# Cross attention of a two-block model: tile 0's softmax taken in halves of heads ahead of tile 1, first expert part's split moved behind

## The diff under test

- PE signals the scores of a tile in two halves of two heads, and the turned shares of tile 0 after four of its eight turns too. The order of PE's instructions is the same.
- DVE takes the largest values by halves. Its order becomes: the halves of tile 0, the copy of tile 1's turned queries (ACT's before), tile 0's four shares, the first half of tile 1, the two half copies of tile 0's turned shares, the second half of tile 1, tile 1's four shares.
- ACT's exponentials wait for a half, and the value products of tile 0 for half a copy.
- The first expert part's split comes on ACT after tile 1's turned shares and on DVE after `low(0)` and the split of the router weights (`wrl`).
- The load of the last norm's gain on GpSimd waits for the second half of tile 1's scores, which is the same point as before.

```diff
--- before.py
+++ after.py
@@ -940,18 +940,18 @@
             mm.then_inc(*c.pe.up("q0"))
 
     def turn_q(t):
-
         pe.wait_ge(*c.s.at(f"q{t}"))
         for j in range(4):
             mm = pe.transpose(bank(4 + t, 128, 128 * j), k.qrow[:, t, 128 * j:128 * j + 128], k.ident)
         mm.then_inc(*c.pe.up(f"qt{t}"))
 
     def cross_scores(t):
-        pe.wait_ge(*(c.s if t else c.v).at(f"qt{t}"))
+        pe.wait_ge(*c.v.at(f"qt{t}"))
         for h in range(4):
             mm = pe.matmul(PS[:, 1024 + 2048 * t + 256 * h:1280 + 2048 * t + 256 * h],
                            lhsT=k.qcT[:, h, 128 * t:128 * t + 128], rhs=k.kcT[:, h, :], start=True, stop=True)
-        mm.then_inc(*c.pe.up(f"sc{t}"))
+            if h % 2:
+                mm.then_inc(*c.pe.up(f"sc{t}.{h // 2}"))
 
     def turn_p(t):
         for n in range(8):
@@ -959,11 +959,16 @@
                 pe.wait_ge(*c.v.at(f"p{t}.{n // 2 + 1}"))
             o = 1024 + 2048 * t + 128 * n
             mm = pe.transpose(PS[:, o:o + 128], k.Lc[:, t, n // 2, 128 * (n % 2):128 * (n % 2) + 128], k.ident)
+            if n == 3:
+                mm.then_inc(*c.pe.up(f"ph{t}"))
         mm.then_inc(*c.pe.up(f"pt{t}"))
 
     def cross_values(t):
-        pe.wait_ge(*(c.s if t else c.v).at(f"pT{t}"))
         for h in range(4):
+            if t:
+                pe.wait_ge(*c.s.at("pT1"))
+            elif h % 2 == 0:
+                pe.wait_ge(*c.v.at(f"pT0.{h // 2}"))
             for j in range(2):
                 mm = pe.matmul(bank(t, 128, 128 * h), lhsT=k.vc[:, j, 128 * h:128 * h + 128],
                                rhs=k.pcT[:, t, 2 * h + j, :], start=j == 0, stop=j == 1)
@@ -1242,14 +1247,15 @@
     v.wait_ge(*c.g.at("rs1"))
     v.tensor_scalar(k.r128, k.rstd, 128 ** -0.5, None, ALU.mult).then_inc(*c.v.up("r128"))
 
-    def largest(t):
-        m4 = k.mx[:, 4 * t:4 * t + 4]
-        v.wait_ge(*c.pe.at(f"sc{t}"))
-        v.tensor_reduce(m4, PS[:, 1024 + 2048 * t:2048 + 2048 * t].rearrange("p (h s) -> p h s", h=4), AX.X,
-                        ALU.max).then_inc(*c.v.up(f"mx{t}"))
+    def largest(t, x):
+
+        m2, p = k.mx[:, 4 * t + 2 * x:4 * t + 2 * x + 2], f"{t}.{x}"
+        v.wait_ge(*c.pe.at("sc" + p))
+        v.tensor_reduce(m2, bank(2 + 4 * t + x).rearrange("p (h s) -> p h s", h=2), AX.X, ALU.max).then_inc(
+            *c.v.up("mx" + p))
         v.wait_ge(*c.v.at("r128"))
-        v.wait_ge(*c.v.at(f"mx{t}"))
-        v.tensor_scalar(m4, m4, k.r128[:, t:t + 1], -1.0, ALU.mult, ALU.mult).then_inc(*c.v.up(f"nm{t}"))
+        v.wait_ge(*c.v.at("mx" + p))
+        v.tensor_scalar(m2, m2, k.r128[:, t:t + 1], -1.0, ALU.mult, ALU.mult).then_inc(*c.v.up("nm" + p))
 
     def share(t, h):
         d = k.dn[:, 8 + 4 * t + h:9 + 4 * t + h]
@@ -1264,23 +1270,30 @@
         v.tensor_tensor(l, bank(t).rearrange("p (h s) -> p h s", h=4), h.bitcast(F32), ALU.subtract).then_inc(
             *c.v.up(f"ol{t}"))
 
-    v.wait_ge(*c.pe.at("qt0"))
-    v.tensor_copy(k.qcT[:, :, 0:128], bank(4).rearrange("p (h s) -> p h s", h=4)).then_inc(*c.v.up("qt0"))
+    def turned_q(t):
+        v.wait_ge(*c.pe.at(f"qt{t}"))
+        v.tensor_copy(k.qcT[:, :, 128 * t:128 * t + 128], bank(4 + t).rearrange("p (h s) -> p h s", h=4)).then_inc(
+            *c.v.up(f"qt{t}"))
+
+    turned_q(0)
     split_lo(v, k, k.after[i])
-    largest(0)
-    share(0, 0)
-    largest(1)
-    for h in range(1, 4):
+    largest(0, 0)
+    largest(0, 1)
+    turned_q(1)
+    for h in range(4):
         share(0, h)
-    share(1, 0)
-    v.wait_ge(*c.pe.at("pt0"))
-    v.tensor_copy(k.pcT[:, 0].rearrange("p a b -> p (a b)"), PS[:, 1024:2048]).then_inc(*c.v.up("pT0"))
-    for h in range(1, 4):
+    largest(1, 0)
+    for x in T:
+        v.wait_ge(*c.pe.at(("ph0", "pt0")[x]))
+        v.tensor_copy(k.pcT[:, 0, 4 * x:4 * x + 4].rearrange("p a b -> p (a b)"), bank(2 + x)).then_inc(
+            *c.v.up(f"pT0.{x}"))
+    largest(1, 1)
+    for h in range(4):
         share(1, h)
-    split_lo(v, k, k.after[i + 1])
+    low(0)
     v.wait_ge(*k.moe.s.at("wrh"))
     v.tensor_tensor(k.wrp[1], k.wr, k.wrp[0].bitcast(F32), ALU.subtract).then_inc(*k.moe.v.up("wrl"))
-    low(0)
+    split_lo(v, k, k.after[i + 1])
     low(1)
     i = k.at["co"]
 
@@ -1427,16 +1440,14 @@
     s.wait_ge(*k.d["wr"].at("wre"))
     s.activation(k.wrp[0], k.wr, ACT.Copy).then_inc(*k.moe.s.up("wrh"))
     row(1)
-    s.wait_ge(*c.pe.at("qt1"))
-    s.activation(k.qcT[:, :, 128:256], bank(5).rearrange("p (h s) -> p h s", h=4), ACT.Copy).then_inc(*c.s.up("qt1"))
-    for t in T:
-        s.wait_ge(*c.v.at(f"nm{t}"))
+    for t in T:
         for h in range(4):
+            if h % 2 == 0:
+                s.wait_ge(*c.v.at(f"nm{t}.{h // 2}"))
             o = 1024 + 2048 * t + 256 * h
             s.activation(k.Lc[:, t, h, :], PS[:, o:o + 256], ACT.Exp, bias=k.mx[:, 4 * t + h:4 * t + h + 1],
                          scale=k.r128[:, t:t + 1], accum_out=k.dn[:, 8 + 4 * t + h:9 + 4 * t + h]).then_inc(
                 *c.s.up(f"ex{t}.{h}"))
-    split_hi(s, k, k.after[i + 1])
 
     def high(t):
         s.wait_ge(*c.pe.at(f"o{t}"))
@@ -1446,6 +1457,7 @@
     high(0)
     s.wait_ge(*c.pe.at("pt1"))
     s.activation(k.pcT[:, 1].rearrange("p a b -> p (a b)"), PS[:, 3072:4096], ACT.Copy).then_inc(*c.s.up("pT1"))
+    split_hi(s, k, k.after[i + 1])
     high(1)
     enter_scalar(s, k, k.moe, 0, 0, c.v.at("xx0.1"))
 
@@ -1966,7 +1978,7 @@
 
 def moe_gpsimd(g, k):
     m = k.moe
-    g.wait_ge(*k.cross.pe.at("sc1"))
+    g.wait_ge(*k.cross.pe.at("sc1.1"))
     g.dma_start(k.gfin, k.a["norm_final"].rearrange("(a n) -> a n", a=1).broadcast_to([128, 1024])).then_inc(
         *k.d["gf"].up("gf"))
     enter_gpsimd(g, k, m)
```

## The program it belongs to

```python
def memory_cross_attention(xn, memn, w_cq, w_ckv, w_co):
    q = (xn @ w_cq).reshape(bsz, s, X_HEADS, X_HEAD_DIM)
    kv = (memn @ w_ckv).reshape(bsz, memn.shape[1], 2, X_HEADS, X_HEAD_DIM)
    k, v = kv[:, :, 0], kv[:, :, 1]
    sc = jnp.einsum('bshd,bmhd->bhsm', q, k).astype(jnp.float32) * (1.0 / math.sqrt(X_HEAD_DIM))
    p = jax.nn.softmax(sc, axis=-1)
    o = jnp.einsum('bhsm,bmhd->bshd', p.astype(v.dtype), v).reshape(bsz, s, X_HEADS * X_HEAD_DIM)
    return o @ w_co
```

## The kernel as it stood

| what | value |
|---|---|
| time, median of 3 runs | 1842.12 us (1840.46 to 1844.32) |
| profiled execution, its own time | 1843.07 us |
| its span | 1841.3 us |
| PE busy | 1790.9 us, 97% of the span |
| DVE busy | 1292.2 us, 70% |
| ACT busy | 1035.8 us, 56% |
| mean granted TensorE clock | 0.992 |

### Its profile

One profiled execution on the slowest core, in us unless ns is written; L12 is line 12 of the kernel. 1 busy time (PEld: TensorE's weight loads), 2 busy tenths in 40 slices (PEclk: granted clock), 3 DMA queues, 4 the chain that ended last, 5 costly groups with the idle time before them and its releaser, 6 DMA issues.

```text
span 1841.3 us, 22468 instructions
## 1 busy us (share of the span) xinstructions
PE 1790.9 (97%) x9239; PEld 1514.8 (82%) x9239; DVE 1292.2 (70%) x1289; ACT 1035.8 (56%) x1070; POOL 102.7 (6%) x106
## 2 busy tenths in 40 slices
PE   8998899999999999999999999999999999999998
PEld 7986778787888887788899888888888889888886
DVE  5876599999999999655468755546554778755554
ACT  5555488888888887544243544434443544434442
POOL 1010110111101000000000000000000100000000
PEclk9999899999999999999999999999999999999999
DMA  9842679999999999655464355545555754546551
GB/s 347 257 149 103 241 291 406 414 391 418 399 412 412 416 412 365 223 188 188 167 246 145 115 198 188 188 169 217 183 183 183 252 191 154 181 160 217 183 188 41
DMA packets 69886, 450.26 MB, mean 245 GB/s; under 512 B 11276, under 2 KB 11640, under 8 KB 18577
## 3 DMA queue, kind: packets, MB, share of 16 engines
q1 hardware_dynamic: 59744, 425.44, 61.2%
q0 software_dynamic: 9824, 22.78, 4.0%
q10 hardware_dynamic: 208, 0.54, 0.1%
HBM read 448.50 MB, written 14.16 MB: 251 GB/s over the span
## 4 chain that ended last, share of the span: by engine, by line
PE 76%; DMA 9%; DVE 8%; ACT 3%; issue 2%; SPq 0%; POOL 0%; ACTq 0%; POOLq 0%; DVEq 0%
PE PS L479 21%; PE PS L481 21%; PE PS L480 21%; DMA ring<-in_wt 8%; PE PS L1589 5%; DVE wl L457 4%; PE PS L1595 2%; PE PS L2203 1%; ACT wh L448 1%; DVE morel L457 1%; ACT yr L1935 1%; PE PS L518 1%; PE PS L2729 1%; DMA y_d<-yr,ints 1%; PE PS L1580 1%
## 5 line engine op out<-in xcount | busy, mean ns | idle before, releaser
L457 DVE TENSOR_TENSOR wl<-ring,wh 128x2048 fp32r<-128x2048 f32 (+1 forms) x350 | 795.6, 2279 | 290.7 <-ACT wh L448 290.2
L448 ACT ACTIVATE wh<-ring 128x2048 fp32r<-128x2048 f32 (+1 forms) x350 | 665.5, 1908 | 309.3 <-PE PS L481 268.9
L479 PE MATMUL PS<-wh,XTh 128*128 128x512 f32 x952 | 379.2, 398 | 7.3 <-DVE XTl L562 3.0
L481 PE MATMUL PS<-wh,XTl 128*128 128x512 f32 x952 | 372.4, 391 | 0.0
L480 PE MATMUL PS<-wl,XTh 128*128 128x512 f32 x952 | 372.1, 391 | 0.0
L479 PEld LDWEIGHTS PS<-wh,XTh 128*128 128x128 f32 x952 | 179.5, 189 | 45.5 <-DVE wl L457 4.0
L481 PEld LDWEIGHTS PS<-wh,XTl 128*128 128x128 f32 x952 | 179.4, 188 | 38.4
L480 PEld LDWEIGHTS PS<-wl,XTh 128*128 128x128 f32 x952 | 179.7, 189 | 35.4 <-issue 0.2
L1589 PE MATMUL PS<-wh,xgT 128*128 128x512 f32 x384 | 155.3, 404 | 0.0
L1589 PE MATMUL PS<-wl,xgT 128*128 128x512 f32 x384 | 151.0, 393 | 0.0
L479 PE MATMUL PS<-wh,hTh 128*128 128x512 f32 x352 | 137.6, 391 | 0.0
(11 more groups left out here) (446 smaller groups left out, 2538.1 us busy)
## 6 DMA issues: line engine op xcount, KB each, us to landing
ring<-in_wt SPq DMA_DIRECT2D x394, 1024.0 KB, 6.8
park<-in_wt SPq DMA_DIRECT2D x4, 1024.0 KB, 6.6
xtmp<-in_norm_g POOLq DMA_DIRECT2D x6, 512.0 KB, 5.6
ring<-in_wt SPq DMA_DIRECT2D x4, 512.0 KB, 7.7
toep<-frow POOLq DMA_DIRECT2D x1, 2048.0 KB, 55.7
y_d<-in_zero POOLq DMA_DIRECT2D x1, 2048.0 KB, 38.5
yy<-y_d POOLq DMA_DIRECT2D x4, 512.0 KB, 5.2
bv<-in_b_b_in POOLq DMA_DIRECT2D x1, 1536.0 KB, 7.3
```

Of the source, the lines that this page charges most:

```text
L448: s.activation(k.pieces(i)[0], k.raw(i), ACT.Copy).then_inc(*k.w_hi.up(i))
L457: v.tensor_tensor(l, k.raw(i), h.bitcast(F32), ALU.subtract).then_inc(*k.w_lo.up(i))
L479: pe.matmul(o, lhsT=left[0], rhs=right[0], start=first, stop=False)
L481: return pe.matmul(o, lhsT=left[1], rhs=right[0], start=False, stop=final)
```

## A guess before measuring

The prediction took the DVE, ACT and PE chain, with PE's waits and half clock, to bound the stage: 3.5 us saved less 0.2 us for loose ends, 1842.1 - 3.3 = 1838.8 us, range 1836.2 to 1841.6.

## On the chip

Run time stayed within half a per cent, down by 0.21%.

The changed kernel took 1836.66 us in the median (1830.86 to 1840.08) against 1841.49 us (1835.92 to 1844.42) for the kernel before. The medians lie 4.8 us apart. The ratio taken from all 20 runs of each is 0.9979, with a 95% interval of 0.997 to 0.9988: 0.21% faster, or 3.9 us, between 2.2 and 5.5 us.

What follows compares the result with a forecast made beforehand.

Steps and rivals of the forecast that it cites:

- What bounds the stage: Before the first product with w_co: PE idles 2.11 us for a share, 1.32 us for a copy, then runs at half clock.
- The new order and the halves: On DVE: tile 1's largest values and tile 0's share copy in halves, about 0.7 us each; tile 1's scores 0.95 us later.
- The size of the stage's gain: First product with w_co starts at about 185.15 instead of 188.69 us, 3.5 us sooner.
- Where it goes after the stage: Load queue waits 16.3 us for the router's product; expert loads, which bound the next stage, start sooner with it.
- loose ends: 0.2 us taken off the stage's 3.5 us gain, leaving 3.3 us for the kernel.
- The time: Whole kernel 1838.8 us; faster by over 0.2% 0.44, within 0.2% 0.53, slower 0.03.
- The way to slower: Reordered splits shift expert loads into worse alignment with PE, costing 4 us more than saved: 1846 us; slower 0.03.

## Afterwards

### Why the kernel became faster, and where the prediction was off

The main cause of the measured 0.21% (ratio 0.9979; 1841.49 to 1836.66 us in the median) is that the first product with `w_co` now starts 11.08 us after tile 0's first score matmul instead of 15.30 us, and the stage between the two is 4.2 us shorter. It takes both parts of the change. With the split of the first expert's part moved alone the stage stayed at 15.53 us and the ratio was 0.9998. With everything but that move the stage was 14.95 us and the ratio 1.0004, because the part's 1.90 us on ScalarE and 2.29 us on VectorE then stood ahead of tile 0's low half. The shorter softmax chain makes room, and the moved split lets PE use it. How much of the kernel's 3.9 us is this stage is not fixed to the microsecond: the change's order without halves took 2.8 us off the stage and gained 1.1 to 5.3 us, but idle matmuls with the moved split took 1.8 us off and gained 2.8 to 6.1 us.

Step by step:

- **What bounds the stage: right.** The forecast said that PE waits for a share and for a whole copy and then runs at half its clock. In the changed kernel tile 0's turning waits for no share, where it had waited 2.11 us; the granted clock is 1.00, where it had been 0.50; and tile 0's values take 2.05 instead of 3.78 us. The forecast put the half clock behind both waits; the trace of before has it at 0.50 from 181.90 us, ahead of the 1.32 us wait for the copy. With the clock held by idle matmuls and the split moved, but the old order and no halves, the stage fell to 13.48 us, so about 1.8 of the 4.2 us can be had by the clock once the split is out of the way; with the same idle matmuls and the split in its old place it fell only to 14.55 us.
- **The new order and the halves: right in kind.** The change's order with whole reductions and whole copies gave a stage of 12.52 us; the halves took it to 11.08 us. Halving pays although each half has its own fixed cost: 512 elements out of PSUM take 0.68 us and 1024 take 1.22 us, so about 0.14 us are paid twice. The Trainium skill, page VectorE: DVE Perf Modes, section "Why PSUM operands drop a tier", says that a float32 operand in PSUM holds VectorE to its plain rate. The trace agrees as far as it goes: 512 more elements cost 0.54 us in the reduction and in the copy alike, about 1.05 ns for each.
- **The size of the stage's gain: too small, and this is the step that missed.** The forecast added up a gain of 3.5 us for the stage, and the traces show 4.2 us. Counted from the first score matmul, the sum put tile 1's scores at an end 5.96 us in; they ended at 5.73 us. It put the copies of tile 0's shares behind all eight turns, to end at 8.16 us; the first half copy ran beside the last four turns and both had ended at 7.64 us. It put the first product at 11.76 us; it came at 11.08 us.
- **Where it goes after the stage: right.** The forecast said that the expert loads hang on the router's product, which would come sooner with the stage. The loads behind it were issued 30.28 us after the first score matmul instead of 34.50 us, so the whole 4.2 us reached them. The 0.2 us taken off for loose ends had no counterpart in the traces.
- **The time: inside the range, near its low end.** The forecast of 1838.8 us (3.3 us faster) held the change to be within 0.2% in the likelier case. Measured were 3.9 us by the ratio (2.2 to 5.5), just beyond 0.2%. The forecast's 3.3 us lies inside that interval too, so the times alone do not tell the under-sized stage (0.7 us) and the loose ends (0.2 us) from noise. The forecast also started from 1842.1 us for the kernel before, which came out at 1841.49 us.
- **The way to slower: did not come for the changed kernel.** The loads behind the router's product came 4.2 us sooner, and the ratio's upper end, 0.9988, is below one. A worse alignment showed in another form, with the split left in place: PE idled 3.83 us, its clock averaged 0.75 over 10 us behind that, and these loads came 2.3 us later than before; the time was that of before within the noise (ratio 1.0004).

### What to carry to other kernels

When a chain of small steps passes between engines, look at the order on the engine that serves two tiles: work for the second tile ahead of the first tile's is paid by every engine behind it. Before taking a chain apart, look for what stands next in the same queues: here a part of a later stage cost nothing while the chain was slow and all of the gain once it was fast, so the two had to move together. A wait on PE can cost twice, once as idle time and once as half a clock for the matmuls behind it: here 16 matmuls took 3.78 us at 0.50 and 2.05 us at 1.00.

### What the runs showed of the hardware

Short idle stretches were enough for the clock to fall. Before, it was at 0.50 from 181.90 us, and the idle stretches of PE in the stage up to there were 0.69, 2.11 and 0.27 us. With the split moved alone, it was at 0.50 right behind an idle stretch of 2.10 us. With idle stretches of 1.41, 0.50, 0.40 and 0.27 us in the changed kernel's stage it stayed at 1.00. Turning follows the clock too: tile 1's eight turns took 1.83 us before, at 0.56 in the mean, and tile 0's eight took 1.04 us after, at 1.00.

At the entry to the experts, behind a branch, VectorE stood idle for something that the profile does not show ("issue") ahead of its first low half there. Timelines before, and of the change, of VectorE and of the first matmul on that part:

```profile
230.36 2.29 DVE L457 TENSOR_TENSOR morel<-park,moreh 128x2048 fp32r<-128x2048 f32 x1 [5.45 <-issue]
...
232.71 0.52 PE L1589 MATMUL PS<-moreh,xgT 128*128 128x512 f32 x1 [1.81 <-DVE morel L457]
```

```profile
221.09 2.29 DVE L457 TENSOR_TENSOR morel<-park,moreh 128x2048 fp32r<-128x2048 f32 x1 [2.13 <-ACT moreh L448]
...
224.09 0.48 PE L1601 MATMUL PS<-moreh,xgT 128*128 128x512 f32 x1
```

The profiles with the split in its old place have this stretch (5.45, 5.67 and 5.21 us idle), and those with the split moved have 2.00 to 2.38 us and wait for ScalarE. It counts on PE: the matmul shown starts 59.3 us after tile 0's first score matmul before and 52.1 us after, so that in these two profiles the lead of 4.2 us at the loads has become 7.2 us. With the split moved alone it starts 56.8 us after, 2.6 us sooner than before, though the loads had no lead there. This would explain why the run with idle matmuls and the moved split gained more than its stage. But with the split moved alone the time was that of before (ratio 0.9998, 0.9988 to 1.0009), which leaves at most 2.2 us for it. Whether the stretch belongs to the order or varies from one execution to the next, and how much of the change's 3.9 us it is, stays open.
